# Hybrid encoder step on one core: PSUM emptied one slot later by ScalarE and VectorE, experts picked two heads ahead in the sample tile, two token-row buffers

## The chip, the cores and the metric

The kernel is one launch on one NeuronCore of a Trainium2 chip. The metric is device time in microseconds. Before the change three runs gave a median of 4593.27 us (4581.66 to 4601.18). All data is float32.

## The reference, cut to what matters

One layer of a streaming encoder is computed for 1024 prompt tokens and 64 sample tokens that share all weights:

```python
h = rmsnorm(x, g_attn)
gq, gk, gv, gg, ga, fq, fk, fv, ff, mq, gates = split_cols(h @ w_in)   # 3608 columns, then 3*1024 gates
# three branches of width 512: gated linear attention, forgetting attention, memory attention
proj = einsum('nbtc,ncd->nbtd', stack([o_gla, o_fox, o_mem]), w_branch)
x = x + einsum('btnd,nbtd->btd', sigmoid(gates), proj) @ w_out
# channel mixer: 8 heads, 16 of 128*128 single-neuron experts each, for every token
h = rmsnorm(x, g_ffn)
s = einsum('thpc,hpkc->thpk', (h @ w_q), sub_keys)     # two sides of 128 scores per head
idx, top = the 16 best sums of (16 best of side 1) x (16 best of side 2)
a = gelu(einsum('thkd,td->thk', u_tab[idx], h));  w = softmax(top) * a
x = x + einsum('thk,thkd->td', w, v_tab[idx])
```

Each table row is 1024 floats; the kernel keeps `u` and `v` rows side by side (8 KB), so a token needs 8 x 16 rows of 8 KB.

## The kernel before, in words

Tokens lie in nine tiles: 0 to 7 are 128 prompt tokens each, tile 8 is the 64 sample tokens. The tiles form four groups, [0], [1, 2], [3, 4, 5] and [6, 7, 8]. There are two streams of work.

The *front* makes a group's scores. Its steps, in order: `in_prep` (norm and transposes), `in_unit` (projection: eight column chunks times the tiles of the group, 451 columns each), `mix`, `fox`, `past` (the three branches), `gate` (24 per group: eight output blocks times three branches; TensorE makes the gate's and the branch's product in the two banks of one of the three PSUM tiles PA, PB, PC, ScalarE takes the sigmoid, VectorE multiplies and adds), `out` (output projection, residual, second norm) and `sco` (four score chunks per tile, 512 columns). Projection units and score units use four PSUM banks in turn.

The *experts* stream consumes the scores. A prompt tile has 8 heads x 8 pairs of experts, the sample tile 8 heads x 4 pairs, since its 64 tokens fill the 128 partitions twice: 544 pairs, numbered 0 to 543. For one pair GpSimd issues two indirect DMAs of 128 rows x 8 KB into two of the eight slots of `ring`, three pairs ahead (`LEAD`). VectorE's `dot` multiplies the `u` halves with the token rows `h_cur` and sums (L1733). ScalarE's `weigh` makes gelu, weight and a diagonal matrix (L1414, L1417, L1422). TensorE adds diagonal x `v` half into `p_y` (L1250). For tiles 0 to 5 (`apart`) the second expert of a pair is added by VectorE's `values` instead (L1749), one pair later, when its weight is there. GpSimd may refill the slots of pair n-4 for pair n once that pair's TensorE and VectorE sums are done. `finish` adds `p_y` to the residual at the first pair of the next tile (L1760), and TensorE's first sum of that tile waits for it.

`pick` finds the 16 experts of a head in four pieces on VectorE: piece 0 the best of both sides (L1675 to L1679), 1 and 2 the best sums, 3 the table indices and softmax weights (L1719, L1723), with an exponential on ScalarE (L1406) beside pieces 2 and 3. At pairs 0 to 3 of head n the pieces of head n+1 run. Scores come by `load_sc` (L901) into two buffers, for head n+2 at the first pair of head n, behind `store_y` of the tile before (L924) on the sync queue. GpSimd waits for the index list of a head at its first pair (L1805 copies it for the sample tile).

`make_plan` writes one order by hand: a list of *slots*, each a pair of the current group with the front steps of the next group beside it, spread by estimated costs, all done 16 pairs before the group's end. Group 3's pairs have nothing beside them. TensorE and the sync queue do the front steps of a slot first and then the pair; ScalarE and VectorE do the pair first and then the front steps (`walk`). While group 0's pairs run, a slot often has two front steps. While group 2's pairs run, many slots have none: 14 of the 38 slots from the first `gate` of group 3 on.

Token rows come by `load_h` (L906, L908) into one buffer `h_cur`, after the last dot of the tile before.

Of the kernel before, what the change touches and what calls it, by code (L numbers as in the profile page):

```python
# [5 lines left out]
U32 = mybir.dt.uint32  # L6
# [5 lines left out]
D = 1024  # L12
# [451 lines left out]
def layer(nc, c, t_in, outs, dram, ctx):  # L464
# [78 lines left out]
    ring = c.ring  # L543
    h_cur = sb("h_cur", [128, D])
    diag = sb("diag", [128, RING, 128])
# [124 lines left out]
    def _(sp):  # L670
# [232 lines left out]
        def load_h(i):  # L903
            T = width_of(i)
            sp.wait_ge(s_spill[i % 2], 32 * (i // 2 + 1))
            sp.dma_start(h_cur[:T, :], h_sp[rows(i), :]).then_inc(s_hcur, 16)  # L906
            if i == TILES:
                sp.dma_start(h_cur[T:2 * T, :], h_sp[rows(i), :]).then_inc(s_hcur, 16)  # L908

# [16 lines left out]
        def pair(i, r, q):  # L926
            n = i * HEADS + r
            if q == 0:
                if r == 0 and i:
                    store_y(i - 1)  # L930
                if n + 2 < len(ALL_HEADS):
                    sp.wait_ge(s_sfree, n + 1)
                    load_sc(n + 2)
                if r == HEADS - 1 and i + 1 < NT:
                    load_x1(i + 1)
            if r == HEADS - 1 and q == pairs_of(i) - 1 and i + 1 < NT:
                sp.wait_ge(s_dot, pair_index(i, r, q) + 1)
                load_h(i + 1)

# [320 lines left out]
    def _(act):  # L1260
# [147 lines left out]
        def weigh(i, r, q):  # L1408
# [7 lines left out]
            for k in range(PAIR):  # L1416
                ins = nc.scalar.mul(wgt[:, c0 + k:c0 + k + 1], gel[:, c0 + k:c0 + k + 1],  # L1417
                                    gw[:, head % 2, c0 + k:c0 + k + 1])
            ins.then_inc(s_ae, 1)
# [8 lines left out]
        def pair(i, r, q):  # L1428
            n = i * HEADS + r
            if q == 0:  # L1430
                act.wait_ge(s_idx, n + 1)
                if i == TILES:
                    link(nc.scalar.copy(gw[SAMPLE_T:128, n % 2, 0:8], gw[0:SAMPLE_T, n % 2, 8:16]))
            weigh(i, r, q)
            if q == 2 and n + 1 < len(ALL_HEADS):
                soften(n + 1)

        walk({"in_prep": in_prep, "in_unit": in_unit_, "mix": mix, "fox": fox,
              "past": past, "gate": gate, "out": out_, "sco": sco_}, {"start": start, "pair": pair}, False)


    @block.vector
    def _(dve):
# [269 lines left out]
        def softmax_weights(n):  # L1713
            i, r = ALL_HEADS[n]
            T = width_of(i)
            if n:

                dve.wait_ge(s_diag, pair_index(*ALL_HEADS[n - 1], 0))
            nc.vector.scalar_tensor_tensor(out=idx[:T, n % 2, :], in0=isel[:T, 0, :], scalar=float(NK),  # L1719
                                           in1=isel[:T, 1, :], op0=ALU.mult, op1=ALU.add)  # L1720
            dve.wait_ge(s_ex, n + 1)
            linked(nc.vector.reciprocal(smx[:T, 2:3], smx[:T, 1:2]))
            nc.vector.tensor_scalar(out=gw[:T, n % 2, :], in0=ex[:T, :], scalar1=smx[:T, 2:3], scalar2=None,  # L1723
                                    op0=ALU.mult).then_inc(s_idx, 1)

        def dot(i, r, q):
# [3 lines left out]
            for k in range(PAIR):  # L1730
                j, turn = (n * PAIR + k) % RING, (n * PAIR + k) // RING
                dve.wait_ge(s_slot[j], 16 * (turn + 1))
                ins = nc.vector.tensor_tensor_reduce(  # L1733
                    out=ring[:, j, 0:D], in0=ring[:, j, 0:D], in1=h_cur[:, :], scale=1.0, scalar=0.0, op0=ALU.mult,
                    op1=ALU.add, accum_out=dots[:, q * PAIR + k:q * PAIR + k + 1])
# [54 lines left out]
        walk({"in_prep": in_prep, "in_unit": in_unit_, "mix": mix, "fox": fox,  # L1790
              "past": past, "gate": gate, "out": out_, "sco": sco_}, {"start": start, "pair": pair, "end": end}, False)


    @block.gpsimd
    def _(pool):
        n_copied = [0]

        def gather(n):
            i, r, q = ALL_PAIRS[n]
            head = i * HEADS + r  # L1800
            if q == 0:
# [111 lines left out]
```

## Time and profile before

| What | Value |
|---|---|
| median of 3 runs | 4593.27 us (4581.66 to 4601.18) |
| the profiled execution | 4590.58 us, its span 4588.9 us |
| TensorE busy, weight loads | 3432.5 us (75%), 1773.8 us (39%) |
| VectorE, ScalarE, GpSimd busy | 2800.5 us (61%), 1582.8 us (34%), 1189.3 us (26%) |
| indirect gathers | 1140.92 MB in queue q0, 63.3% of 16 DMA engines |
| all other DMA | 341.86 MB in q1, 20.4% |
| mean rate of the DMA engines | 324 GB/s |

The shares are means over stretches with different limits, so the table says little by itself. The first gather pair is multiplied at 418.8 us; before that lie the constants, the memory keys and group 0's front. From there on the 544 pairs and the front of groups 1 to 3 run side by side. A stretch is read by its own busy times, by TensorE's waits in it and by the share of time in which the DMA engines are busy.

### The profile page before, as it was taken

To read this page: it belongs to the slowest core of one execution; us is meant where nothing else is said; L and a number is where in the kernel's file an instruction comes from. 1 tells how busy PE (TensorE), PEld (TensorE's weight loads), DVE (VectorE), ACT (ScalarE), POOL (GpSimd) and SP (SyncE) were. 2 spreads that over 40 slices of the span, in tenths; PEclk is the share of its full clock that TensorE was granted. 3 is DMA by queue.
4 is the path that set the end of the run, shared out by engine and by line. 5 is a ranking of instruction groups with operands and counts; after the bars stand their busy time and mean duration, and the time that the engine had idled before them with its cause. 6 is when DMAs were issued, how large, how long until landed. Compare 5 with 4: busy or idle time off the path is not lost.

```text
span 4588.9 us, 33986 instructions
## 1 busy us (share of the span) xinstructions
PE 3432.5 (75%) x10219; PEld 1773.8 (39%) x10219; DVE 2800.5 (61%) x6048; ACT 1582.8 (34%) x3680; POOL 1189.3 (26%) x1122
## 2 busy tenths in 40 slices
PE   5775866995987769989598666658888767777755
PEld 4462445841444434544143444325443222223211
DVE  1113464548566756555876887756666876766665
ACT  1211253423225544432322554424432223333322
POOL 0001111113221212222333222232223444444422
PEclk8887977997987779999699777779989889999988
DMA  7467856889976787789999889788989999999966
GB/s 245 170 233 271 317 192 224 319 332 382 354 306 243 278 301 290 296 320 360 372 420 386 314 302 325 246 335 323 360 320 386 384 403 421 421 411 420 407 273 281
DMA packets 298493, 1484.95 MB, mean 324 GB/s; under 512 B 42741, under 2 KB 112373, under 8 KB 147717
## 3 DMA queue, kind: packets, MB, share of 16 engines
q0 software_dynamic: 156672, 1140.92, 63.3%
q1 hardware_dynamic: 141636, 341.86, 20.4%
q8 instruction: 81, 1.33, 0.1%
q14 instruction: 104, 0.84, 0.0%
HBM read 1415.59 MB, written 67.08 MB: 323 GB/s over the span
## 4 chain that ended last, share of the span: by engine, by line
PE 45%; DMA 18%; DVE 17%; issue 8%; ACT 7%; POOL 2%; SPq 1%; POOLq 0%; DVEq 0%; ACTq 0%
PE c_p_y L1250 12%; DMA c_ring<-in_uv,l_idx 11%; DVE c_ring L1733 7%; PE c_PB L982 4%; PE c_PC L982 4%; PE c_PA L1192 3%; PE c_PB L1237 3%; PE c_PA L1237 3%; PE c_PB L1192 2%; PE c_PC L1192 2%; DVE l_ysb L1749 2%; POOL c_ring L1814 2%; DMA c_area<-oT_sp 2%; PE c_PA L1220 2%; PE c_PB L1195 1%
## 5 line engine op out<-in xcount | busy, mean ns | idle before, releaser
L1814 POOL DMA_INDIRECT c_ring<-in_uv,l_idx x1088 | 1182.8, 1087 | 3245.8 <-DVE l_ysb L1749 1943.2
L1250 PE MATMUL c_p_y<-c_ring,l_diag 128*128 128x512 f32 (+1 forms) x2816 | 1551.1, 691 | 570.5 <-ACT l_diag L1422 553.6
L1733 DVE CUSTOM_DVE_ANT_0 c_ring<-c_ring,l_h_cur 128x1024 f32<-128x1024 f32 x1088 | 1298.5, 1220 | 373.3 <-DMA c_ring<-in_uv,l_idx 319.4
L1250 PEld LDWEIGHTS c_p_y<-c_ring,l_diag 128*128 128x128 f32 (+1 forms) x2816 | 556.5, 209 | 1379.5 <-ACT l_diag L1422 764.1
L1414 ACT ACTIVATE l_gel<-l_dots 128x2 f32<-128x2 f32 x544 | 110.7, 204 | 1608.4 <-DVE l_dots L1733 1607.1
L1749 DVE SCALAR_TENSOR_TENSOR l_ysb<-c_ring,l_wgt,l_ysb 128x1024 f32<-128x1024 f32 x384 | 491.7, 1281 | 1.0 <-ACT l_diag L1422 1.0
L1414 ACT ACT_TABLE_LOAD x208 | 266.9, 1283 | 50.1 <-DVE l_dots L1733 46.7
L1417 ACT ACTIVATE l_wgt<-l_gel,l_gw 128x1 f32<-128x1 f32 x1088 | 261.2, 287 | 17.8
L1422 ACT ACTIVATE l_diag<-c_ident,l_wgt 128x128 f32<-128x128 f32 x640 | 242.9, 398 | 16.7
L982 PE MATMUL c_PB<-c_area 128*128 128x451 f32 (+1 forms) x576 | 226.1, 546 | 2.8 <-DMA c_area<-in_w_in 2.8
L982 PE MATMUL c_PC<-c_area 128*128 128x451 f32 (+1 forms) x576 | 224.4, 542 | 3.8 <-DMA c_area<-in_w_in 3.8
L1192 PE MATMUL c_PA<-c_area 128*128 128x128 f32 (+3 forms) x512 | 135.5, 422 | 114.9 <-DMA c_area<-oT_sp 112.8
L1633 DVE TENSOR_TENSOR c_area<-c_area,c_PA 128x128 f32<-128x128 f32 (+3 forms) x32 | 14.0, 437 | 235.2 <-ACT c_area L1371 235.2
L1192 PEld LDWEIGHTS c_PA<-c_area 128*128 128x128 f32 x512 | 96.1, 208 | 158.5 <-issue 130.3
L982 PEld LDWEIGHTS c_PB<-c_area 128*128 128x128 f32 (+1 forms) x576 | 106.3, 186 | 122.1 <-issue 117.6
L982 PEld LDWEIGHTS c_PC<-c_area 128*128 128x128 f32 (+1 forms) x576 | 105.1, 183 | 121.1 <-issue 114.9
L1132 PE MATMUL c_PC<-c_ident,c_area 128*128 128x128 f32 (+2 forms) x328 | 67.8, 323 | 99.1 <-ACT c_area L1358 55.1
L1237 PE MATMUL c_PA<-c_area 128*128 128x512 f32 (+1 forms) x288 | 130.3, 607 | 1.9 <-ACT c_area L1380 1.9
L1237 PE MATMUL c_PB<-c_area 128*128 128x512 f32 (+1 forms) x288 | 128.3, 599 | 2.6 <-DMA c_area<-rw_sp 2.6
L1192 PE MATMUL c_PC<-c_area 128*128 128x128 f32 (+3 forms) x512 | 126.8, 402 | 0.0
L1192 PE MATMUL c_PB<-c_area 128*128 128x128 f32 (+3 forms) x512 | 123.8, 395 | 0.0
L1132 PEld LDWEIGHTS c_PC<-c_ident,c_area 128*128 128x128 f32 (+2 forms) x328 | 45.2, 167 | 161.1 <-ACT c_area L1358 74.1
(284 smaller groups left out, 3728.9 us busy)
## 6 DMA issues: line engine op xcount, KB each, us to landing
c_area<-in_w_gb SPq DMA_DIRECT2D x32, 2304.0 KB, 11.6
c_area<-in_w_in SPq DMA_DIRECT2D x32, 1804.0 KB, 9.3
c_area<-rw_sp SPq DMA_DIRECT2D x16, 2048.0 KB, 10.3
c_ring<-in_uv,l_idx POOLq DMA_INDIRECT x1088, 9.4
c_area<-in_w_out SPq DMA_DIRECT2D x8, 2048.0 KB, 10.4
proj<-c_area SPq DMA_DIRECT2D x64, 225.5 KB, 7.7
c_area<-proj SPq DMA_DIRECT2D x8, 1288.0 KB, 5.8
c_ring<-in_w_qT SPq DMA_DIRECT2D x16, 512.0 KB, 7.5
```

Of the source, the lines that this page charges most:

```text
L982: ins = mm_(banks[2 + u % 4][:T, :PW], hT_in[:, dt, j * 128:j * 128 + T], w[:, dt * PW:(dt + 1) * PW], start=dt == 0, stop=dt == DT - 1)
L1132: ins = tr_(PC[:widths[b], (b % 4) * 128:(b % 4) * 128 + T], prob[h % 2][:T, b * 128:b * 128 + widths[b]], c.ident[:T, :T])
L1192: mm_(ps[:, 0:N], w[:, at:at + 128], g_hT[:, e, 0:N], start=e == 0, stop=e == DT - 1)
L1220: ins = mm_((PA, PB)[j % 2][:T, half * 512:(half + 1) * 512], mixT[:, dt, j * 128:j * 128 + T], w[:, dt * 512:(dt + 1) * 512], start=dt == ...
L1237: ins = mm_(banks[v % 4][:T, :], hT_out[:, dt, j * 128:j * 128 + T], w[:, dt * 512:(dt + 1) * 512], start=dt == 0, stop=dt == DT - 1)
L1250: ins = mm_(p_y[:T, e * 512:(e + 1) * 512], diag[:, j, :T], ring[:, j, D + e * 512:D + (e + 1) * 512], start=r == 0 and q == 0 and k == 0, ...
L1414: a_(gel[:, c0:c0 + PAIR], dots[:, c0:c0 + PAIR], ACT.Gelu).then_inc(s_ae, 1)
L1417: ins = nc.scalar.mul(wgt[:, c0 + k:c0 + k + 1], gel[:, c0 + k:c0 + k + 1], gw[:, head % 2, c0 + k:c0 + k + 1])
L1422: ins = nc.scalar.mul(diag[:, (n * PAIR + k) % RING, :T], unit[:, :T], wgt[:, c0 + k:c0 + k + 1])
L1733: ins = nc.vector.tensor_tensor_reduce(out=ring[:, j, 0:D], in0=ring[:, j, 0:D], in1=h_cur[:, :], scale=1.0, scalar=0.0, op0=ALU.mult, op1 ...
L1749: nc.vector.scalar_tensor_tensor(out=y[:T, :], in0=ring[:T, j, D:2 * D], scalar=wgt[:T, col:col + 1], in1=y[:T, :], op0=ALU.mult, op1=ALU. ...
L1814: nc.gpsimd.indirect_dma_start(out=ring[:, j, :], out_offset=None, in_=t_in["uv"][:, :], in_offset=bass.IndirectOffsetOnAxis(ap=idx[:, hea ...
```

## The change: what it does

- A second walk, `trail`, is used by ScalarE and VectorE. Steps of the kinds `in_unit`, `gate` and `sco` that stand in a slot are held back until the pair of the next slot is done. A step of another kind first flushes what is held. TensorE, GpSimd and the sync queue keep `walk`.
- `pick_at` says what is picked where: prompt heads as before (head n+1 at pairs 0 to 3 of head n), in the last prompt head (63) heads 64 and 65, and in sample head n head n+2.
- `idx` and `gw` have three buffers, and the wait ahead of writing them looks one head further back.
- `h_cur` has two buffers; `load_h` for tile i+1 moves from the end of tile i to the first pair of its last head, behind `load_x1`, and waits for the first dots of tile i instead of its last.

```diff
+def pick_at(i, r, q):
+    n = i * HEADS + r
+    if i == TILES:
+        n += 2
+    elif n == TILES * HEADS - 1:
+        n += 1 + q // 4
+    else:
+        n += 1
+        if q >= 4:
+            return None, None
+    return (n, q % 4) if n < len(ALL_HEADS) else (None, None)
...
-    h_cur = sb("h_cur", [128, D])
+    h_cur = [sb(f"h_cur{k}", [128, D]) for k in range(2)]
...
-    idx = sb("idx", [128, 2, TOPK], U32)
-    gw = sb("gw", [128, 2, TOPK])
+    idx = sb("idx", [128, 3, TOPK], U32)
+    gw = sb("gw", [128, 3, TOPK])
...
+    def trail(front, experts):
+        left = []
+        for expert, beside in PLAN:
+            if expert and expert[0] in experts:
+                experts[expert[0]](*expert[1:])
+            for step in left:
+                front[step[0]](*step[1:])
+            left = []
+            for step in beside:
+                if step[0] in ("in_unit", "gate", "sco") and expert:
+                    left.append(step)
+                elif step[0] in front:
+                    for old in left:
+                        front[old[0]](*old[1:])
+                    left = []
+                    front[step[0]](*step[1:])
...
         def load_h(i):
             T = width_of(i)
+            if i >= 2:
+                sp.wait_ge(s_dot, pair_index(i - 1, 0, 0))
             sp.wait_ge(s_spill[i % 2], 32 * (i // 2 + 1))
-            sp.dma_start(h_cur[:T, :], h_sp[rows(i), :]).then_inc(s_hcur, 16)
+            sp.dma_start(h_cur[i % 2][:T, :], h_sp[rows(i), :]).then_inc(s_hcur, 16)
...
                 if r == HEADS - 1 and i + 1 < NT:
                     load_x1(i + 1)
-            if r == HEADS - 1 and q == pairs_of(i) - 1 and i + 1 < NT:
-                sp.wait_ge(s_dot, pair_index(i, r, q) + 1)
-                load_h(i + 1)
+                    load_h(i + 1)
...
             weigh(i, r, q)
-            if q == 2 and n + 1 < len(ALL_HEADS):
-                soften(n + 1)
+            head, piece = pick_at(i, r, q)
+            if piece == 2:
+                soften(head)
...
-            if n:
-                dve.wait_ge(s_diag, pair_index(*ALL_HEADS[n - 1], 0))
+            if n >= 3:
+                dve.wait_ge(s_diag, pair_index(*ALL_HEADS[n - 2], 0))
...
-            pick(i * HEADS + r + 1, q)
+            pick(*pick_at(i, r, q))
```

On ScalarE and VectorE `walk(..., False)` becomes `trail(...)`. Every `head % 2` and `n % 2` that picks a buffer of `idx` or `gw` becomes `% 3`.

## Rows read from the trace of the kernel before

**Rows 1.** The page, DMA queues: packets, MB, share of 16 engines' span.

```profile
q0 software_dynamic: 156672, 1140.92, 63.3%
```

**Rows 2.** Stretches: start:end us, length, engines' busy us, granted clock, DMA share, GB/s.

```profile
1151.10:1336.10 185.00, 185.00 (x477) 89.74 (x475) 107.89 (x217) 38.65 (x113) 47.10 (x46) 1.00 0.92 355
...
1725.00:1986.20 261.20, 240.29 (x668) 130.86 (x668) 157.53 (x323) 108.48 (x198) 58.02 (x58) 0.95 0.78 300
...
2293.70:2521.60 227.90, 211.67 (x524) 89.97 (x523) 167.28 (x336) 55.49 (x168) 83.75 (x70) 1.00 0.99 403
...
3098.70:3381.30 282.60, 235.93 (x702) 139.89 (x701) 192.63 (x382) 122.25 (x238) 75.44 (x74) 0.92 0.87 340
...
3477.10:3611.20 134.10, 124.10 (x272) 48.17 (x271) 93.01 (x181) 30.54 (x94) 47.58 (x41) 0.97 0.95 377
...
3694.90:4025.30 330.40, 244.92 (x512) 95.60 (x512) 227.06 (x546) 111.79 (x352) 139.78 (x128) 0.96 1.01 416
4025.30:4354.90 329.60, 247.93 (x512) 97.33 (x512) 225.29 (x545) 112.01 (x353) 138.19 (x129) 0.95 1.01 414
4354.90:4584.30 229.40, 133.76 (x256) 37.10 (x256) 137.82 (x381) 62.76 (x195) 62.94 (x65) 0.82 0.71 281
```

**Rows 3.** TensorE's waits, gates of group 2 (1725 to 1986): us, times, longest.

```profile
PE c_p_y L1250 <- ACT l_diag L1422: 20.9, 6, 3.7
```

**Rows 4.** The same, gates of group 3 (3099 to 3381).

```profile
PE c_p_y L1250 <- ACT l_diag L1422: 46.7, 14, 3.7
```

**Rows 5.** The same, scores of group 3 (3477 to 3611).

```profile
PE c_p_y L1250 <- ACT l_diag L1422: 10.0, 4, 2.6
```

**Rows 6.** Timeline of group 3's gates: start us, duration us, engine, line, [idle before].

```profile
3151.35 1.88 PE L1250 MATMUL c_p_y<-c_ring,l_diag 128*128 128x512 f32 x4
...
3151.55 0.44 ACT L1371 ACTIVATE c_area<-c_PC 128x320 f32<-128x320 f32 x1 [1.73 <-PE c_PC L1195]
...
3153.14 1.22 DVE L1733 CUSTOM_DVE_ANT_0 c_ring<-c_ring,l_h_cur 128x1024 f32<-128x1024 f32 x1
...
3171.53 3.68 PE L1250 MATMUL c_p_y<-c_ring,l_diag 128*128 128x512 f32 x4 [2.93 <-ACT l_diag L1422]
```

**Rows 7.** Timeline of TensorE at the end of tile 7.

```profile
4336.29 3.70 PE L1250 MATMUL c_p_y<-c_ring,l_diag 128*128 128x512 f32 x8 [1.27 <-ACT l_diag L1422]
4341.25 3.70 PE L1250 MATMUL c_p_y<-c_ring,l_diag 128*128 128x512 f32 x8 [1.26 <-ACT l_diag L1422]
```

**Rows 8.** Waits of all engines in the sample tile (4355 to 4584).

```profile
POOL l_idx L1805 <- DVE l_gw L1723: 126.6, 7, 22.5
...
DVE c_ring L1733 <- DMA l_h_cur<-h_sp: 10.4, 1, 10.4
```

**Rows 9.** Timeline of GpSimd and VectorE at the second sample head.

```profile
4379.83 0.18 POOL L1805 COPY l_idx<-l_idx 64x8 uint32<-64x8 uint32 x1 [22.49 <-DVE l_gw L1723]
4380.54 0.97 POOL L1814 DMA_INDIRECT c_ring<-in_uv,l_idx  x1 [0.53 <-POOL l_idx L1805]
...
4386.21 1.23 DVE L1733 CUSTOM_DVE_ANT_0 c_ring<-c_ring,l_h_cur 128x1024 f32<-128x1024 f32 x1 [6.45 <-DMA c_ring<-in_uv,l_idx]
```

**Rows 10.** All dots (L1733): what VectorE's idle time before them waited for.

```profile
  DMA l_h_cur<-h_sp: 46.4, 7
```

**Rows 11.** The same, tiles 6 and 7 alone.

```profile
  DMA l_h_cur<-h_sp: 14.6, 2
```

**Rows 12.** Sync queue at the start of the sample tile.

```profile
4363.59 0.34 SPq L924 DMA_DIRECT2D out_y<-l_ysb  x1
```

**Rows 13.** Loads of scores (L901), all tiles.

```profile
DMA to landing us min/median/max: 2.6/7.9/21.4
```

**Rows 14.** VectorE in the sample tile's first pair: start of piece 0, next dot.

```profile
4363.48 0.28 DVE L1675 MAX8 l_v<-l_sc 64x8 f32<-64x128 f32 x1
...
4366.82 1.23 DVE L1733 CUSTOM_DVE_ANT_0 c_ring<-c_ring,l_h_cur 128x1024 f32<-128x1024 f32 x1
```

**Rows 15.** TensorE's waits, scores of group 2 (2066 to 2175).

```profile
PE c_p_y L1250 <- ACT l_diag L1422: 2.6, 1, 2.6
```

More of the change, by code:

```diff
@@ L904, in load_h @@
             T = width_of(i)
+            if i >= 2:
+                sp.wait_ge(s_dot, pair_index(i - 1, 0, 0))
             sp.wait_ge(s_spill[i % 2], 32 * (i // 2 + 1))
-            sp.dma_start(h_cur[:T, :], h_sp[rows(i), :]).then_inc(s_hcur, 16)
+            sp.dma_start(h_cur[i % 2][:T, :], h_sp[rows(i), :]).then_inc(s_hcur, 16)
             if i == TILES:
-                sp.dma_start(h_cur[T:2 * T, :], h_sp[rows(i), :]).then_inc(s_hcur, 16)
+                sp.dma_start(h_cur[i % 2][T:2 * T, :], h_sp[rows(i), :]).then_inc(s_hcur, 16)
         def load_x1(i):
@@ L1417, in weigh @@
                 ins = nc.scalar.mul(wgt[:, c0 + k:c0 + k + 1], gel[:, c0 + k:c0 + k + 1],
-                                    gw[:, head % 2, c0 + k:c0 + k + 1])
+                                    gw[:, head % 3, c0 + k:c0 + k + 1])
             ins.then_inc(s_ae, 1)
@@ L1432, in pair @@
                 if i == TILES:
-                    link(nc.scalar.copy(gw[SAMPLE_T:128, n % 2, 0:8], gw[0:SAMPLE_T, n % 2, 8:16]))
+                    link(nc.scalar.copy(gw[SAMPLE_T:128, n % 3, 0:8], gw[0:SAMPLE_T, n % 3, 8:16]))
             weigh(i, r, q)
-            if q == 2 and n + 1 < len(ALL_HEADS):
-                soften(n + 1)
-        walk({"in_prep": in_prep, "in_unit": in_unit_, "mix": mix, "fox": fox,
-              "past": past, "gate": gate, "out": out_, "sco": sco_}, {"start": start, "pair": pair}, False)
+            head, piece = pick_at(i, r, q)
+            if piece == 2:
+                soften(head)
+        trail({"in_prep": in_prep, "in_unit": in_unit_, "mix": mix, "fox": fox,
+               "past": past, "gate": gate, "out": out_, "sco": sco_}, {"start": start, "pair": pair})
     @block.vector
@@ L1715, in softmax_weights @@
             T = width_of(i)
[L1716 to L1719 removed]
+            if n >= 3:
+                dve.wait_ge(s_diag, pair_index(*ALL_HEADS[n - 2], 0))
+            nc.vector.scalar_tensor_tensor(out=idx[:T, n % 3, :], in0=isel[:T, 0, :], scalar=float(NK),
                                            in1=isel[:T, 1, :], op0=ALU.mult, op1=ALU.add)
@@ L1722, in softmax_weights @@
             linked(nc.vector.reciprocal(smx[:T, 2:3], smx[:T, 1:2]))
-            nc.vector.tensor_scalar(out=gw[:T, n % 2, :], in0=ex[:T, :], scalar1=smx[:T, 2:3], scalar2=None,
+            nc.vector.tensor_scalar(out=gw[:T, n % 3, :], in0=ex[:T, :], scalar1=smx[:T, 2:3], scalar2=None,
                                     op0=ALU.mult).then_inc(s_idx, 1)
@@ L1733, in dot @@
                 ins = nc.vector.tensor_tensor_reduce(
-                    out=ring[:, j, 0:D], in0=ring[:, j, 0:D], in1=h_cur[:, :], scale=1.0, scalar=0.0, op0=ALU.mult,
+                    out=ring[:, j, 0:D], in0=ring[:, j, 0:D], in1=h_cur[i % 2][:, :], scale=1.0, scalar=0.0, op0=ALU.mult,
                     op1=ALU.add, accum_out=dots[:, q * PAIR + k:q * PAIR + k + 1])
@@ L1784, in pair @@
                 finish(i - 1)
-            pick(i * HEADS + r + 1, q)
+            pick(*pick_at(i, r, q))
         def end():
             finish(NT - 1)
-        walk({"in_prep": in_prep, "in_unit": in_unit_, "mix": mix, "fox": fox,
-              "past": past, "gate": gate, "out": out_, "sco": sco_}, {"start": start, "pair": pair, "end": end}, False)
+        trail({"in_prep": in_prep, "in_unit": in_unit_, "mix": mix, "fox": fox,
+               "past": past, "gate": gate, "out": out_, "sco": sco_}, {"start": start, "pair": pair, "end": end})
     @block.gpsimd
@@ L1804, in gather @@
                     n_copied[0] += 1
-                    pool.tensor_copy(idx[SAMPLE_T:128, head % 2, 0:8], idx[0:SAMPLE_T, head % 2, 8:16])\
+                    pool.tensor_copy(idx[SAMPLE_T:128, head % 3, 0:8], idx[0:SAMPLE_T, head % 3, 8:16])\
                         .then_inc(s_idx2, 1)
@@ L1815, in gather @@
                     out=ring[:, j, :], out_offset=None, in_=t_in["uv"][:, :],
-                    in_offset=bass.IndirectOffsetOnAxis(ap=idx[:, head % 2, col:col + 1], axis=0)
+                    in_offset=bass.IndirectOffsetOnAxis(ap=idx[:, head % 3, col:col + 1], axis=0)
                 ).then_inc(s_slot[j], 16)
```

2 lines of the change are left out of this document (removed).

## The prediction

> **What bounds the kernel now.** I read the table of stretches first, then TensorE's waits inside each stretch, then timelines where a wait repeats. The span has three kinds of stretch, and the change meets each differently.
>
> *TensorE-bound.* In group 2's projection (1151 to 1336 us) TensorE is busy 185.00 of 185.00 us at a full granted clock [rows 2]. The front step of a slot lies between two expert sums and covers the whole chain dot, weigh, diagonal. Emptying PSUM earlier or later gives nothing there. Group 1's projection and gates look the same.
>
> *Front with empty slots.* In group 3's gates (3099 to 3381) TensorE is busy 235.93 of 282.60 us, and its only wait is for the diagonal, 14 times, 46.7 us [rows 2, 4]. Fourteen is the number of slots there without a front step. The timeline shows why. ScalarE starts the sigmoid at 3151.55, when TensorE has left the gate for the pair's sum; VectorE multiplies after it and can start the next dot only at 3153.14 [rows 6]. If the next slot has a gate, that is hidden behind it. If it is empty, TensorE stands for 3 to 3.7 us, and the sum after the gap takes 3.68 us where it takes 1.88 back to back [rows 6]. Group 2's gates have 6 such waits, 20.9 us [rows 3]; group 3's scores have 4, 10.0 us [rows 5].
>
> *DMA-bound.* In tiles 6 and 7 the DMA engines are busy at share 1.01, with 416 and 414 GB/s [rows 2], and expert sums start 4.96 us apart [rows 7]. Two gathers of 1140.92/1088 = 1.049 MB [rows 1] each 4.97 us are 422 GB/s. Group 3's projection, at 0.99, is DMA-bound as well [rows 2].
>
> The sample tile is none of the three: 229.4 us for 32 pairs, 7.17 a pair, at a DMA share of 0.71, with TensorE and VectorE busy 134 and 138 us [rows 2]. There GpSimd waits 7 times, 126.6 us, for the index list [rows 8]: piece 3 of the next head is done in the last pair of this one, so no gather can be issued three pairs ahead. The ring runs dry, and the next dot waits 6.45 us for its first gather [rows 9]. The start of the tile adds 10.4 us for `h_cur` [rows 8].
>
> **The change part by part.** The sum is made against the profiled execution, 4590.6 us, of which the span is 4588.9; it lies 2.7 us under the median of the runs shown.
>
> A, *sample picks two ahead, with the switch to tile 8.* Every sample head then has its list before its first gather's turn, and the gathers can follow each other at the rate of rows 7: 32 x 4.97 = 159 us. Can the engines follow? TensorE needs 133.76/32 = 4.2 us a pair, VectorE 137.82/32 = 4.3 [rows 2], both under 4.97, VectorE with little room. One new stall: in the first sample pair piece 0 of head 66 needs scores whose load the sync queue issues behind `store_y` of tile 7, and that waits for `finish`, which VectorE does just before this piece. (Before, head 65 was picked here and its scores had long been in.) The store is issued when finish ends [rows 12], the load behind it lands 7.9 us later by the median [rows 13]. Behind the waiting VectorE stand the dots of pairs 513 on, and behind them TensorE and GpSimd. The ring is three pairs ahead, so the stall is not paid whole: 7.9 + 3.3 for the piece [rows 14] against one spacing of 4.97 leaves about 6. After that `load_sc` is two heads ahead. So the tile takes 165 us in place of 229.4: **-64**. Bounds: -70 (no stall), -25 (VectorE's order costs 6 us a pair, 32 x 6.4).
>
> B, *token rows in two buffers.* Seven dots waited for `h_cur`, 46.4 us [rows 10]. The one of 10.4 is in A; tiles 6 and 7 have 14.6 us [rows 11]. The gathers of that moment are landed or under way, so the ring stands still for nearly all of the wait, and the time counts because the stretch is DMA-bound: -13. What is late next is `finish`, which holds TensorE's first sum of a tile some 2 us; the ring covers that. The other four (21.4 us) lie where a front runs. Two of them, tiles 1 and 3, stand ahead of `in_prep`, which VectorE does behind the dot and TensorE waits for; the other two are partly covered. I take 14 of the 21.4. Together **-27**, bounds -10 and -36. The loads themselves stay 0.5 MB each, moved some 7 pairs earlier on the sync queue, behind `load_x1`; their wait for the dots of the tile's first pair is long met, as is the spill's.
>
> C, *gates of group 2.* ScalarE and VectorE do pair n+1 while TensorE still makes the gate of slot n, so in an empty slot its diagonal is ready and both sums run back to back. Gone are the 20.9 us and, 6 times, 3.68 - 1.88 us of slow sums: **-32**. DMA share is 0.78 there, so nothing stands in the way. Bounds: -21 and -32.
>
> D, *gates of group 3.* By the same count 46.7 + 14 x 1.5 = 68 us (the gaps differ, I take 1.5). But DMA share is 0.87 already. At the 0.99 of the projection stretch 282.6 us cannot become less than 248: **-34**. Bounds: -10 and -68.
>
> E, *scores and projections elsewhere.* Group 3's scores: share 0.95, so 134.1 x (1 - 0.95/0.99) = 5; group 2's scores have one gap of 2.6 [rows 15], 3. Group 3's projection: 0, the DMA holds it. **-8**, bounds 0 and -13.
>
> What the held steps cost: a PSUM bank stays full one slot longer. TensorE's next use of it is three gates or four units later. In group 1, with two gates a slot, gate u+3 needs the multiply of gate u, which VectorE does in the slot between behind dot, values and piece: 2.4 us, an add about as long as one dot, at most 3.3, and sigmoid and multiply, under 9 us. A gate takes (240 - 28 x 1.9)/24 = 7.8 us in group 2 [rows 2], so some 5.2 for group 1's 256 columns in place of 384, and two of them with a sum make 12 us until TensorE is at that gate. The cost is nothing; if that cover went, see the third rival. Stores of projections and scores follow their evacuation and move up to a slot later; the weight load behind them on the sync queue has more than ten us to spare. Table loads on ScalarE keep their alternation. The wait for `s_diag` moves back a head: 0.
>
> Sum: 4590.6 - 64 - 27 - 32 - 34 - 8 = 4425.6; with the median 2.7 higher, **4428 us**.
>
> **A rule against it.** The rows give 414 to 416 GB/s over 660 us [rows 2]. The Trainium skill (DMA: Bandwidth & Descriptors, section Bandwidth) says that between HBM and SBUF the HBM side binds, at about 358 GB/s for a core. By that an expert pair would take 5.9 us and the sample tile 188, and D and E would vanish. The traces of tiles 6 and 7 disagree, so it has a small chance below, as the fourth rival.
>
> **The rivals.**
> 1. *The DMA takes back what the gates give.* D and E are 0 and C is only 21: 4590.6 - 112 = 4479, with the median 4481. For: 0.87 and 0.95 are means, and weight loads of 2 MB come in bursts. Against: 0.99 is reached beside the projection.
> 2. *The sample tile goes from the index wait to VectorE's order.* Pieces lie in all four pairs of every head there, the dots need 2.4 us, and VectorE is the tightest after the DMA: A is 25, time 4467. For: 4.3 of 4.97 us without semaphores. Against: 4.3 of 4.97 leaves 13%, and the ring evens out long and short pieces.
> 3. *Slower: PSUM is given back too late.* Place: the 48 gate slots of groups 2 and 3. If a gate found its tile still full, TensorE would wait for the next pair's dots (2.4), a piece (3.3) [rows 14] and the sigmoid (0.44) [rows 6], 6.2 us; 48 x 6.2 = 298, so 4726. It decides from the point where the gather of pair n+1 lands after TensorE has used all three tiles, since the evacuation now stands behind that dot; 27 such waits eat the whole gain. Against: three gates are 19 us or more, and the ring is three pairs ahead.
> 4. *The gathers fall to the rate beside weight loads,* 355 GB/s as in 1151 to 1336 [rows 2], once the front gives them no pauses: 5.9 us a pair, A 35, D and E 0: 4500.
> 5. *More than forecast:* D is not held by the DMA, and the tile switches give all: 4390.
>
> **How the numbers follow.** Forecast 0.62 (4405 to 4452); rival 1 0.13, rival 2 0.08, rival 3 0.05, rival 4 0.03, rival 5 0.09. The range reaches to rivals 1 and 2 and the near side of 5: 4398 to 4485. This kernel's measurement tells a change from none at about 0.5%, 23 us. Only rival 3 and a change that stalls somewhere unseen end slower: 0.05. Between lies 0.02, above 0.93.
>
> **What would show it.** In the profile after: GpSimd's wait for the index list gone in the sample tile, pairs there 4.97 us apart, one wait of VectorE for scores of some 7 us at its start; no wait for `h_cur`; TensorE's waits for the diagonal gone in group 2's gates and nearly gone in group 3's, whose DMA share rises to 0.97 or more; group 1's stretches as long as before. Wrong if TensorE waits at a gate for VectorE's multiply (rival 3), if the sample pairs stay above 6 us, or if group 3's gates keep their length.

## The result, and the profile after

The changed kernel takes 4445.71 us (median of three runs, 4437.1 to 4445.82) where the kernel before takes 4593.27: a ratio of 0.9683, 95% interval 0.9664 to 0.9702. Another set of five runs gave 0.9708 (0.9684 to 0.9732). Forecast was 4428 with a range of 4398 to 4485. The profiled execution took 4445.82 us, its span 4444.1, so the spans differ by 144.8 us.

The page first: line, engine, operation, busy us and mean ns, then idle time before it by what ended it.

```profile
q0 software_dynamic: 156672, 1140.92, 64.7%
...
L1284 PE MATMUL c_p_y<-c_ring,l_diag 128*128 128x512 f32 (+1 forms) x2816 | 1510.5, 676 | 451.5 <-ACT l_diag L1456 444.3
L1768 DVE CUSTOM_DVE_ANT_0 c_ring<-c_ring,l_h_cur 128x1024 f32<-128x1024 f32 x1088 | 1302.8, 1221 | 365.1 <-DMA c_ring<-in_uv,l_idx 356.6
```

The same bytes move, and there are as many dots as before. No dot waits for the token rows any more [rows 10]. The work is the same; what went is waits, and with them products at the low clock: TensorE was busy for 3432.5 us before and is for 3389.7 us now. Where the waits went, the table of stretches tells (columns as in [rows 2]; the lines of 1941, 3285 and 3522 are output projection of group 2, of group 3, and the last 16 pairs of group 2, which have nothing beside them):

```profile
1146.00:1331.00 185.00, 184.96 (x476) 89.69 (x474) 112.83 (x229) 40.18 (x117) 52.10 (x46) 1.00 0.93 358
1713.20:1941.00 227.80, 227.77 (x668) 126.54 (x666) 159.14 (x328) 110.59 (x200) 69.01 (x58) 1.00 0.87 339
1941.00:2033.60 92.60, 66.55 (x152) 30.16 (x152) 40.47 (x78) 24.01 (x50) 16.27 (x16) 0.87 0.75 289
2256.20:2476.40 220.20, 214.19 (x525) 91.92 (x525) 171.62 (x341) 56.22 (x172) 80.69 (x70) 0.98 1.01 419
3052.30:3285.20 232.90, 217.78 (x701) 133.35 (x699) 182.17 (x363) 113.89 (x225) 75.98 (x74) 0.99 0.98 399
3285.20:3396.70 111.50, 75.37 (x169) 31.02 (x170) 68.46 (x144) 34.54 (x75) 25.88 (x25) 0.85 0.84 329
3396.70:3522.30 125.60, 121.14 (x274) 48.36 (x273) 96.24 (x187) 31.90 (x98) 47.02 (x41) 0.98 0.99 397
3522.30:3606.50 84.20, 46.63 (x65) 14.83 (x63) 73.16 (x146) 22.21 (x68) 38.29 (x32) 0.78 1.00 405
3606.50:3934.40 327.90, 242.80 (x512) 94.55 (x512) 227.41 (x548) 112.00 (x353) 135.26 (x128) 0.98 1.01 420
3934.40:4267.00 332.60, 243.88 (x513) 95.30 (x512) 234.42 (x582) 115.03 (x358) 138.77 (x129) 0.97 1.01 411
4267.00:4439.50 172.50, 124.35 (x256) 34.76 (x256) 126.71 (x341) 59.61 (x190) 67.23 (x65) 0.92 0.90 370
```

Set against [rows 2] and against the lengths of the other stretches of the kernel before, which are cut at the same expert sums:

| stretch | before | after | difference | forecast |
|---|---|---|---|---|
| sample tile | 229.4 | 172.5 | -57 | -64 |
| tiles 6 and 7 | 660.0 | 660.5 | 0 | -13 |
| last 16 pairs of groups 0, 1 with `in_prep` of the next | 234.4 | 229.5 | -5 | up to -14 |
| gates of group 2 | 261.2 | 227.8 | -33 | -32 |
| gates of group 3 | 282.6 | 232.9 | -50 | -34 |
| projection of group 3 | 227.9 | 220.2 | -8 | 0 |
| scores of groups 2 and 3 | 242.6 | 231.3 | -11 | -8 |
| output projections of groups 2 and 3 | 176.0 | 204.1 | **+28** | 0 |
| the rest (start, group 1's front, branches) | | | -9 | 0 |

The last row has no cause that a run shows: cut at the same sums, the branches of group 3 alone take between 569 and 584 us in the kernels of this document, whatever was changed.

Group 1's gates (141.5 us) and group 2's projection (185.0) are unchanged to a tenth. The -5 of the third row does not come from the token rows: the kernel with the held steps alone has it too (229.3 us, x1), and so has the changed kernel without the second buffer (228.8, x7).

TensorE's waits, gates of group 3; in group 2's gates it has none at all [rows 3, 4]:

```profile
PE c_p_y L1284 <- ACT l_diag L1456: 15.1, 7, 4.1
```

The timeline of ScalarE, VectorE and TensorE in one slot without a gate shows the new order, and why a small wait is left:

```profile
3217.59 0.49 DVE L1672 TENSOR_TENSOR c_area<-c_area 128x320 f32<-128x320 f32 x1
...
3218.02 1.88 PE L1284 MATMUL c_p_y<-c_ring,l_diag 128*128 128x512 f32 x4
3218.12 1.23 DVE L1768 CUSTOM_DVE_ANT_0 c_ring<-c_ring,l_h_cur 128x1024 f32<-128x1024 f32 x1
...
3221.74 1.98 PE L1284 MATMUL c_p_y<-c_ring,l_diag 128*128 128x512 f32 x4 [1.84 <-ACT l_diag L1456]
...
3223.00 0.44 ACT L1405 ACTIVATE c_area<-c_PC 128x320 f32<-128x320 f32 x1
```

The dot now starts with the sum of the pair before it (3218.12), not behind the sigmoid of the gate; that sigmoid comes at 3223.00, behind the pair. The sum waits 1.84 us and takes 1.98, where it waited 2.93 and took 3.68 [rows 6]. Here VectorE came to the dot late because it was still at the last operation of the gate held one slot earlier (3217.59).

The longest wait of GpSimd in the sample tile, and the tile's start on VectorE and then on the sync queue:

```profile
POOL c_ring L1847 <- PE c_p_y L1284: 81.5, 27, 16.1
```

```profile
4266.99 1.23 DVE L1795 TENSOR_TENSOR l_ysb<-c_p_y,l_ysb 128x1024 f32<-128x1024 f32 x1 [0.29 <-PE c_p_y L1284]
...
4277.97 0.29 DVE L1710 MAX8 l_v<-l_sc 64x8 f32<-64x128 f32 x1 [9.75 <-DMA l_sc<-sc_sp]
...
4268.24 0.34 SPq L960 DMA_DIRECT2D out_y<-l_ysb  x1
4268.63 1.10 SPq L935 DMA_DIRECT2D l_sc<-sc_sp  x2
```

GpSimd's wait for the index list is gone [rows 8]; it now waits for free slots. The forecast stall for the scores of head 66 is there, 9.8 us. The DMA engines still have work while VectorE waits; they run low behind the wait (columns as above):

```profile
4272.00:4277.00 5.00, 0.00 (x0) 0.00 (x0) 0.00 (x0) 0.00 (x0) 1.90 (x2) 0.85 1.03 424
...
4282.00:4287.00 5.00, 1.89 (x3) 0.64 (x4) 4.90 (x15) 1.27 (x5) 0.00 (x0) 0.50 0.35 142
```

From 4297 to 4427 us they move 400 to 422 GB/s again, and the pairs run some 5.05 us apart.

The loss is in the output projections. TensorE's waits there, the first two lines from group 2 and the last two from group 3; the wait for `in_w_out` did not exist before in either:

```profile
PE c_PA L1254 <- DMA c_area<-in_w_out: 8.7, 1, 8.7
PE c_p_y L1284 <- ACT l_diag L1456: 8.4, 2, 7.4
...
PE c_p_y L1284 <- ACT l_diag L1456: 18.3, 4, 7.4
PE c_PA L1254 <- DMA c_area<-in_w_out: 13.1, 1, 13.1
```

The second half of `w_out` (2 MB) is issued when the last gate has been made (1939.29 and 3281.75 us) and landed 20.3 and 26.0 us later; before it had taken 10.4 us both times. In group 2 the time from its issue to its first product was 10.6 us before (1984.49 to 1995.05) and is 11.7 until TensorE comes to it now (1951.03), so the room did not shrink; the landing doubled. In group 3 the room went from 18.4 us to 13.0 as well. TensorE's timeline of group 2's output projection shows what the wait costs:

```profile
1942.18 7.13 PE L1254 MATMUL c_PA<-c_area 128*128 128x512 f32 x16 [1.21 <-DVE c_area L1674]
1949.15 1.88 PE L1284 MATMUL c_p_y<-c_ring,l_diag 128*128 128x512 f32 x4
1959.69 9.58 PE L1254 MATMUL c_PA<-c_area 128*128 128x512 f32 x16 [8.66 <-DMA c_area<-in_w_out]
```

Five-microsecond windows of the same place (columns as above):

```profile
1945.00:1950.00 5.00, 5.00 (x13) 2.14 (x12) 0.74 (x1) 0.69 (x3) 0.00 (x0) 1.00 1.04 424
...
1955.00:1960.00 5.00, 0.31 (x1) 0.34 (x2) 0.00 (x0) 0.00 (x0) 0.00 (x0) 0.50 1.04 426
1960.00:1965.00 5.00, 5.00 (x7) 2.00 (x7) 0.00 (x0) 0.00 (x0) 0.00 (x0) 0.53 0.54 222
```

The DMA engines are full (424 and 426 GB/s) while TensorE stands; its granted clock falls from 1.00 (2.4 GHz) to 0.50 (1.2 GHz) in the wait, and the product that follows takes 9.58 us in place of 7.13. A wait of 8.7 us has cost 11 (8.7 + 9.58 - 7.13).

### The profile page after: what moved, and what is told of

Its sections match the earlier page's. It is cut to its first block, busy times and chain, and to the rows that moved or that the text cites. A ratio compares the mean times of both kernels' runs of the same rounds, so it can differ in the third digit from the quotient of the medians.

```text
span 4444.1 us, 33979 instructions
## 1 busy us (share of the span) xinstructions
PE 3389.7 (76%) x10219; PEld 1759.7 (40%) x10219; DVE 2805.9 (63%) x6048; ACT 1582.2 (36%) x3679; POOL 1216.8 (27%) x1122
## 4 chain that ended last, share of the span: by engine, by line
PE 40%; DMA 24%; DVE 18%; ACT 6%; issue 6%; POOL 2%; SPq 1%; POOLq 0%; DVEq 0%; ACTq 0%
DMA c_ring<-in_uv,l_idx 17%; PE c_p_y L1284 11%; DVE c_ring L1768 7%; PE c_PB L1016 4%; PE c_PC L1016 4%; DVE l_ysb L1784 3%; PE c_PA L1271 2%; PE c_PA L1226 2%; PE c_PB L1271 2%; PE c_PB L1226 2%; PE c_PC L1226 2%; DMA c_area<-oT_sp 2%; POOL c_ring L1847 2%; PE c_PA L1254 1%; DMA c_area<-in_w_out 1%
## 5 line engine op out<-in xcount | busy, mean ns | idle before, releaser
L1847 POOL DMA_INDIRECT c_ring<-in_uv,l_idx x1088 | 1210.0, 1112 | 3203.8 <-PE c_p_y L1284 1400.0
L1284 PE MATMUL c_p_y<-c_ring,l_diag 128*128 128x512 f32 (+1 forms) x2816 | 1510.5, 676 | 451.5 <-ACT l_diag L1456 444.3
L1451 ACT ACTIVATE l_wgt<-l_gel,l_gw 128x1 f32<-128x1 f32 x1088 | 261.2, 287 | 17.9
L1271 PE MATMUL c_PA<-c_area 128*128 128x512 f32 (+1 forms) x288 | 130.3, 607 | 1.9 <-ACT c_area L1414 1.9
L1254 PE MATMUL c_PA<-c_area 128*128 128x512 f32 (+1 forms) x192 | 91.3, 632 | 24.9 <-DMA c_area<-in_w_out 21.8
```

The lines of the kernel that those rows point to most:

```text
L1254: ins = mm_((PA, PB)[j % 2][:T, half * 512:(half + 1) * 512], mixT[:, dt, j * 128:j * 128 + T], w[:, dt * 512:(dt + 1) * 512], start=dt == ...
L1271: ins = mm_(banks[v % 4][:T, :], hT_out[:, dt, j * 128:j * 128 + T], w[:, dt * 512:(dt + 1) * 512], start=dt == 0, stop=dt == DT - 1)
L1284: ins = mm_(p_y[:T, e * 512:(e + 1) * 512], diag[:, j, :T], ring[:, j, D + e * 512:D + (e + 1) * 512], start=r == 0 and q == 0 and k == 0, ...
L1847: nc.gpsimd.indirect_dma_start(out=ring[:, j, :], out_offset=None, in_=t_in["uv"][:, :], in_offset=bass.IndirectOffsetOnAxis(ap=idx[:, hea ...
```

## The experiments

Theory: the change is the sum of three separate gains and one loss. Holding the steps takes waits out of the gates of groups 2 and 3; picking ahead brings the sample tile to the rate of the gathers; the second token-row buffer gives next to nothing, because its waits lay where the DMA engines had work anyway; and behind the faster gates the second load of `w_out` comes too late. The rival in each case stands in the expectation. All ratios are to the kernel before on the same chip; stretches are cut as above.

### x0_after_again: the changed kernel once more

No edit. 

> The changed kernel again, on the chip of the three that follow, to compare them with. Both theories: 4446 us, within 8.

Measured: 4450.9 us, 0.9708 (0.9684 to 0.9732). Sample tile 173.7, output projections 89.3 and 112.2 (80.2 and 95.8 before), tiles 6 and 7 662.1 us. The give-back repeats.

### x1_trail_only: the held steps alone

```diff
# before.py, on ScalarE and VectorE
-        walk({...}, {...}, False)
+        trail({...}, {...})
```

> The kernel before with the held evacuation alone (no picks two ahead, one token-row buffer). Theory: the gates of groups 2 and 3 lose the waits for the diagonal (28 + 5 and 50 us), projection and scores of groups 2 and 3 give 19, and 28 us come back as waits for the second output weight, whose load takes 20 to 26 us behind gathers in place of 10.4: 4519 us. Rival: the longer output stretches of the changed kernel have another cause (the moved token-row load); then this kernel keeps the whole gain of the held steps and lies near 4491 us, with the output stretches as before.

Measured: 4502.22 us, 0.9813 (0.9793 to 0.9834). Gates of groups 2 and 3, cut at the same sums as above:

```profile
1711.10:1938.90 227.80, 227.78 (x668) 126.55 (x667) 159.10 (x328) 110.62 (x200) 67.61 (x58) 1.00 0.88 341
...
3054.50:3291.00 236.50, 216.50 (x701) 132.21 (x699) 182.03 (x363) 113.70 (x225) 74.68 (x73) 0.99 0.97 393
```

They took 261.2 and 282.6 us before. Scores of group 3 take 125.9 us, the output projections 89.0 and 111.3, the sample tile 230.1, unchanged. The total lies between the two forecasts (4519 and 4491) and decides nothing; the stretches do: the gates' gain and the output stretches' loss both come with `trail` alone.

### x2_pick_only: picking ahead in the sample tile alone

```diff
# before.py
+def pick_at(i, r, q): ...            # as in the change
-    idx = sb("idx", [128, 2, TOPK], U32)
+    idx = sb("idx", [128, 3, TOPK], U32)   # gw too
```

> The kernel before with the picks two ahead in the sample tile and three buffers of indices and weights alone. Theory: the sample tile goes from 229 to 173 us, the stall for the scores of head 66 and the wait for the token rows lie partly beside each other: 4538 us. Rival: the gain needs the second token-row buffer too; then the tile stays above 185 us and the time above 4548 us.

Measured: 4536.1 us, 0.9903 (0.9878 to 0.9928). The sample tile takes 180.9 us, so its gain does not need the second token-row buffer. The gates of groups 2 and 3, the output projections and tiles 6 and 7 (330.6 and 330.7) are as before, to within a us or so.

### x3_hcur_only: two token-row buffers alone

```diff
# before.py
+    h_cur = [sb(f"h_cur{k}", [128, D]) for k in range(2)]
...
                 if r == HEADS - 1 and i + 1 < NT:
                     load_x1(i + 1)
+                    load_h(i + 1)
```

> The kernel before with two token-row buffers alone. Theory: in tiles 6 and 7 the waits for the rows (14.6 us) were covered, since the DMA engines had gathers and loads to move all the while, and they give nothing; tiles 1 and 3 give some 6 us each at the norm steps, the sample tile up to 10: 4573 us. Rival (the prediction's step B): every wait for rows in a DMA-bound stretch counts, tiles 6 and 7 become 13 us shorter together: 4556 us.

Measured: 4580.95 us, 0.9991 (0.9981 to 1.0). All seven waits for `h_cur` are gone, 46.4 us of them, and the kernel is some 4 us faster by the ratio, 9 at most by its interval. Both forecasts (4573 and 4556) were too low. Stretches of this kernel (last 16 pairs of group 0, `in_prep` of group 2, then tiles 6 and 7):

```profile
1033.20:1123.00 89.80, 49.21 (x65) 15.84 (x64) 76.08 (x157) 23.30 (x72) 37.36 (x32) 0.74 1.00 395
1123.00:1147.90 24.90, 11.24 (x34) 7.08 (x34) 20.28 (x49) 15.33 (x28) 3.75 (x4) 0.64 0.87 349
...
3688.90:4018.00 329.10, 246.74 (x513) 96.39 (x512) 227.16 (x546) 111.93 (x353) 140.18 (x128) 0.96 1.01 418
4018.00:4349.40 331.40, 245.81 (x513) 96.00 (x512) 225.83 (x545) 112.01 (x354) 138.96 (x129) 0.96 1.01 414
```

`in_prep` got shorter (30.6 us before, 24.9 here; group 3's 34.6 and 28.0), but the 16 pairs ahead of it, at a DMA share of 1.00, got longer: 85.1 and 84.1 us before, 89.8 and 89.9 here. The token rows now travel there. What the tile switch gains the tail pays, all but 1 us of each. Tiles 6 and 7 are 660.5 us against 660.0. The sample tile is 225.3 us against 229.4: of its wait of 10.4 us, 4 came back.

### x7_no_hcur: the changed kernel with one token-row buffer

The edit of x3 taken back out of the changed kernel.

```diff
# after.py
-    h_cur = [sb(f"h_cur{k}", [128, D]) for k in range(2)]
+    h_cur = sb("h_cur", [128, D])
...
-                    load_h(i + 1)
+            if r == HEADS - 1 and q == pairs_of(i) - 1 and i + 1 < NT:
+                sp.wait_ge(s_dot, pair_index(i, r, q) + 1)
+                load_h(i + 1)
```

> The changed kernel with one token-row buffer as before, loaded after the last dot of a tile. Theory: tiles 6 and 7 keep their 660 us together; tiles 1 and 3 lose 6 us each; at the sample tile the load of rows and the load of scores lie one behind the other: 4461 us. Rival: 27 us are lost as the prediction's step B says, 13 of them in tiles 6 and 7: 4473 us.

Measured: 4451.86 us, 0.9708 (0.9692 to 0.9724), below both forecasts (4461 and 4473) and the same as the changed kernel within the intervals. The last 16 pairs with `in_prep` sum to 228.8 us for groups 0 and 1 (229.5 in the changed kernel), so the 6 us expected at each of tiles 1 and 3 are not lost. Of the stretches that the second buffer can reach, only the sample tile differs: 181.7 us against 172.5 and 173.7.

### x10_more_bytes: more bytes in tiles 6 and 7

```diff
# after.py, sync queue, pair(i, r, q)
+            if i in (6, 7) and q in (2, 6):
+                u = 2 * (n - 6 * HEADS) + q // 4
+                if u:
+                    sp.wait_ge(s_more, 16 * u)
+                sp.dma_start(more[:, :], x1[rows(i), :]).then_inc(s_more, 16)
```

> The changed kernel with 16 more loads of 128 rows x 4 KB (0.524 MB) in each of tiles 6 and 7, on the sync queue, into a buffer that nobody reads: 8.4 MB more a tile. Nothing waits for them. Theory: tiles 6 and 7 last as long as their bytes take, so removing the two waits for the token rows could not shorten them; then each tile grows by 8.4 MB / 0.415 MB per us = 20 us, the two from 660 to about 700 us, and the sample tile and everything before stay as they are. Rival: they are set by the chain of the pairs (GpSimd's refill behind TensorE's and VectorE's sums), with idle time in the DMA engines that the share of 1.01 hides; then the extra loads fit in and the two tiles stay within 5 us of 660.

Measured (one run): 4495.23 us. Tiles 6, 7 and 8 of this kernel:

```profile
3609.80:3961.20 351.40, 255.10 (x512) 99.81 (x512) 228.47 (x548) 112.02 (x353) 134.83 (x129) 0.93 1.01 418
3961.20:4314.40 353.20, 255.37 (x512) 99.79 (x512) 234.35 (x581) 114.98 (x358) 134.68 (x129) 0.94 1.01 409
4314.40:4488.90 174.50, 120.39 (x257) 33.77 (x256) 127.11 (x341) 59.63 (x191) 64.87 (x65) 0.94 0.90 368
```

The two tiles grow from 660.5 to 704.6 us, 44 where 40 was expected, at the same rate, 418 and 409 GB/s (420 and 411 without them); the sample tile stays. Loads that nobody waits for lengthen the tiles by their bytes. This supports what x3 left as an inference: the tiles are bound by bytes, and removing a wait during which the bytes keep moving cannot shorten them.

### x4_scores_first: the score load ahead of the store of `y`

```diff
# after.py, sync queue, pair(i, r, q), q == 0
-                if r == 0 and i:
-                    store_y(i - 1)
                 if n + 2 < len(ALL_HEADS):
                     sp.wait_ge(s_sfree, n + 1)
                     load_sc(n + 2)
+                if r == 0 and i:
+                    store_y(i - 1)
```

> The changed kernel with the load of a head's scores issued ahead of the store of the finished tile on the sync queue. Theory: the 9.8 us for which VectorE waits for the scores of head 66 go, the gap of 13 us in TensorE's sums at the second sample pair goes with it, and the DMA engines win what they lost there, 8 us: 8 us under the changed kernel. Rival: the DMA engines had a backlog of gathers through that gap, as in tiles 6 and 7, and it moves the end by less than 2 us.

Measured: 4433.19 us, 0.9671 (0.9652 to 0.9689). VectorE's start of the sample tile:

```profile
4263.94 1.23 DVE L1795 TENSOR_TENSOR l_ysb<-c_p_y,l_ysb 128x1024 f32<-128x1024 f32 x1 [0.31 <-PE c_p_y L1284]
4265.09 0.28 DVE L1710 MAX8 l_v<-l_sc 64x8 f32<-64x128 f32 x1
```

No wait between `finish` and piece 0. The tile takes 165.4 us against 173.7 in the same set of runs, 5.17 a pair, as in tiles 6 and 7. That is the price of the stall: 8 us. The medians say 18 us; no stretch shows the other 10, and the five runs of x0 alone spread from 4439 to 4465.

### x5_gap: more room ahead of the second output step

```diff
-    steps += [(("out", g, p), 7.0) for p in range(2 * n + 1)]
+    steps += [(("out", g, p), 21.0 if p == 1 and g >= 2 else 7.0) for p in range(2 * n + 1)]
```

> The changed kernel with two pairs put between the first and the second output step of group 3 and one in group 2 (cost 21 for 7 of that step in the written order). Theory: the second output weight lands while TensorE does those pairs, so its waits of 8.7 and 13.1 us for it go; the pairs moved there are missing as fillers elsewhere, so 10 to 20 us are won. Rival: the weight is late because the DMA engines are the bound there, and the wait only moves to the pairs' gathers: time within 3 us of the changed kernel.

Measured: 4422.64 us, 0.9649 (0.963 to 0.9669). In group 2 the load of `w_out` landed after 9.2 us and TensorE does not wait for it; in group 3 it took 27.7 us and TensorE still waits once. The edit did not do it in group 2 by room: from issue to product are 12.2 us (1937.24 to 1949.44) against 11.7 in the changed kernel. What helped is the quick landing, and that comes with the new spread of the steps: it is 9.2 and 8.7 us in x6 and x9, which share it, and 16.4 and 16.5 in x1 and x4, which do not. The price of one output step changed the whole plan, so the run does not test room. Group 2's output projection on TensorE, and group 3's wait:

```profile
1939.04 7.13 PE L1254 MATMUL c_PA<-c_area 128*128 128x512 f32 x16
...
1949.44 7.03 PE L1254 MATMUL c_PA<-c_area 128*128 128x512 f32 x16
...
PE c_PA L1254 <- DMA c_area<-in_w_out: 8.4, 1, 8.4
```

The plan's cost spreads all steps of a group anew, so the stretches can't be compared one by one. From the first `mix` to the last slot that was an output step, group 2 takes 694.6 us (699.1 in x0), group 3 912.6 (920.0). The spans of the profiled executions say 16 us, the medians 28 with intervals of 9 each; more than expected, and part of it is the other spread of the steps, which this run does not separate.

### x6_both: x4 and x5 together

> The changed kernel with both, scores loaded first and the pairs between the first two output steps. Theory: both gains add, 18 to 28 us under the changed kernel. Rival: 0 to 5 us.

Measured: 4420.38 us, 0.9634 (0.9616 to 0.9651). The sample tile keeps its 165.4 us. Against x0 that is 31 us by the medians, 10 by the spans of the profiled executions, where 18 to 28 were expected. On top of x5 it is hardly more than that interval can tell; group 3 from `mix` to output took 919.9 us here, so x5's gain in group 3 did not repeat, group 2's 701.1 neither. What holds is the wait that went.

### x9_out_too: output steps held as well

```diff
# x6_both, trail
-                if step[0] in ("in_unit", "gate", "sco") and expert:
+                if step[0] in ("in_unit", "gate", "out", "sco") and expert:
```

> The changed kernel with the two edits of x6_both (score load ahead of the store of y; the second step of each output stretch planned at 21 instead of 7), and output-projection steps held back one slot on ScalarE and VectorE as well. Theory: the waits of TensorE for the diagonal in the output stretches (8.4 us twice in group 2's, 18.3 us four times in group 3's in the changed kernel) come from slots in which the evacuation of the output step stands ahead of the next dot, as in the gates before, so they go: 10 to 25 us off the two output stretches, the whole at 0.960 to 0.962 of before (x6_both 0.9634). Rival: the group's next step is the norm, which needs the held step, so the wait moves from the diagonal to VectorE's norm (before at L1656 and L1691, 7.8 and 3.9 us) and nothing is gained, 0.963 to 0.964.

Measured: 4397.22 us, 0.9592 (0.9573 to 0.9611), the fastest kernel here. Output projections of groups 2 and 3, cut at the same sums as above; the plan of x5 puts the first output step two or three slots earlier, ahead of these cuts, in x6 as here, so the stretches can be compared with x6 and not with the table:

```profile
1951.20:2021.30 70.10, 55.34 (x137) 25.43 (x137) 44.27 (x85) 25.09 (x53) 19.15 (x17) 0.90 0.91 373
3273.00:3364.60 91.60, 65.72 (x154) 27.02 (x154) 66.77 (x142) 31.99 (x73) 26.73 (x25) 0.85 0.99 384
```

and TensorE's waits in the second:

```profile
PE c_PC L1242 <- DVE c_area L1691: 10.8, 2, 8.6
PE c_PA L1254 <- DMA c_area<-in_w_out: 8.2, 1, 8.2
PE c_p_y L1284 <- ACT l_diag L1456: 6.9, 2, 5.7
```

The two stretches take 70.1 and 91.6 us against 75.6 and 106.4 in x6, 20 us less. Theory and rival are both partly met: in group 2 the wait for the diagonal is gone and the wait for VectorE's norm has grown to 14.8 us; in group 3 the diagonal keeps 6.9 us. The gain is larger than what was taken back.

## Why the prediction was right, and where it was not

The total is right: -148 us measured between the medians, -165 forecast, and the result lies in the range. That is partly luck, since the errors cancel: the forecast was too large by 22 us for the stretches of the token rows, 28 for the output projections and 7 for the sample tile, and too small by 16 for group 3's gates, 8 for its projection, 3 for the scores, 1 for group 2's gates and 9 for the rest.

**A, sample tile: right.** -57 where -64 stood. x2 alone gives 48.5 (229.4 to 180.9), and the `h_cur` wait, 8 to 9 us by x7, gives the rest. Two sizes were off. The stall cost 8 us (x4), I had taken 6; the load was issued at 4268.63 and VectorE went on at 4277.97, 9.3 us later, where I had put the median of 7.9. And a pair takes 5.05 to 5.17 us, not 4.97: I had taken one spacing of [rows 7], while 330.4 us for 64 pairs [rows 2] is 5.16. Besides its two gathers a tile moves its residual, token rows and scores, and with the DMA full these bytes count too.

**B, token rows: failed.** -27 forecast, about -2 in these stretches (x3: +0.5 in tiles 6 and 7, -2 in the last pairs with `in_prep`). The step that failed is "the ring stands still for nearly all of the wait, and the time counts because the stretch is DMA-bound". The conclusion is the wrong way round: if the stretch is bound by the DMA, then its engines are not idle in that wait. The kernel before shows it at the switch to tile 6, in the wait of VectorE and five-microsecond windows around it:

```profile
3697.72 1.23 DVE L1733 CUSTOM_DVE_ANT_0 c_ring<-c_ring,l_h_cur 128x1024 f32<-128x1024 f32 x1 [6.66 <-DMA l_h_cur<-h_sp]
```

```profile
3690.00:3695.00 5.00, 3.78 (x4) 1.18 (x4) 1.05 (x1) 0.97 (x4) 1.87 (x2) 0.54 1.01 424
3695.00:3700.00 5.00, 0.00 (x0) 0.00 (x0) 2.28 (x3) 0.00 (x0) 0.00 (x0) 0.50 1.02 428
3700.00:3705.00 5.00, 2.29 (x3) 1.18 (x4) 4.69 (x17) 1.38 (x5) 1.87 (x2) 0.50 0.77 252
```

The gathers under way fill the wait at 424 and 428 GB/s; only behind it comes a dip of 5 us, worth some 2 us of bytes, and x3, which has neither wait nor dip, is no faster over tiles 6 and 7. x10 shows it from the other side: +8.4 MB a tile is +22 us a tile. The sum in bytes would have told it ahead: 64 x 2.098 MB and 2 to 3 MB of other loads at 415 GB/s are some 330 us, the tile's length before and after. For tiles 1 and 3 I looked at the switch alone (it did get 6 and 7 us shorter in x3) and not at the tail in front of it, where the load was moved to and which the DMA binds.

**C, gates of group 2: right** to a microsecond (-33 for -32): no wait is left and the slow sums went with them; TensorE is busy for 227.77 of 227.8 us.

**D, gates of group 3: the mechanism right, the floor mis-sized.** -50 for -34. I had put the floor at 248 us, by busy share: 282.6 x 0.87 / 0.99. The share is the time that packets took, and it does not fix the rate: 0.99 stood beside 403 GB/s in group 3's projection before [rows 2] and stands beside 384 in the output projection of x9. By bytes the floor is 282.6 us x 340 GB/s = 96.1 MB, at 419 GB/s (the rate that the projection of group 3 reached) 229 us; measured are 232.9 at 399 GB/s. That stretch does not rest on the floor either: it is 217.8 us of TensorE's own work and the 7 waits of 15.1 us that remain. The gain is 31.6 us of waits and 18.2 of busy time, close to the slow sums of my count (14 x 1.5 = 21). The -8 in group 3's projection, forecast at 0, is the same error: its 0.99 was 403 GB/s, and the same bytes at 419 take 219 us (220.2 measured). Scores of group 3: by bytes 134.1 x 377/419 = 121 us, measured 125.6.

**E, scores: right in size,** -11 for -8.

**The cost of holding: right where I looked.** Group 1's gates and group 2's projection are unchanged and no gate waits for VectorE's multiply, so rival 3 falls. Wrong was the sentence that "the weight load behind them on the sync queue has more than ten us to spare". I had asked when it is issued, not how soon it is used nor what its landing would be behind gates without gaps: before, in group 2, it landed 0.2 us ahead of its use. The price is +28 us, 22 of it waits for `w_out` (8.7 and 13.1), and behind each a slowed product, 2.5 us more each time (9.58 and 9.59 in place of 7.13). The held steps also have a price of their own there, 1.2 and 0.8 us in which the first output product waits for VectorE's last gate. x1 shows that this comes with `trail`; x5 loses the wait in group 2, with a landing of 9.2 us and next to no more room. Why the same load took 9.2 us in x5 and 20.3 in the changed kernel, issued 2 us apart, is argued only: in the latter the engines were full for 25 us from 1935 on (393 to 426 GB/s), in x5 from 1940 on (403 to 427), with 322 in the five us before. So the loss is shown as a wait for a load that lands late; the cause of the late landing stays open.

**The rivals.** 1 (the DMA takes back what the gates give) did not occur in the gates, but its idea did, one stretch later. 2 fell: VectorE's order costs nothing, pairs reach 5.17 us. 4 fell: 419 GB/s beside group 3's projection, 399 beside its gates, 411 to 420 in tiles 6 and 7. The Trainium skill's figure of about 358 GB/s (DMA: Bandwidth & Descriptors, Bandwidth) is passed in all of these; the measurement decides. The same section says that each core gets about 358 with both cores of the pair streaming, and here one core runs the kernel. 5 was right in its first half, wrong in its second; its time should have read 4385 (34 and 9 us below 4428), not 4390.

**The parts add up:** x1, x2 and x3 save 1.87, 0.97 and 0.09%, together 2.93; the whole saves 2.92 in x0 and 3.17 in the first runs. Each of these has an interval of 0.1 to 0.25 on either side, so this is a coarse check: no large part is missing.

## What to carry to other kernels

Where the DMA engines stay full through a wait, as in tiles 6 and 7, removing it gains nothing: divide the bytes of the stretch by the rate that a full stretch reaches, and take a gain only down to that length, or to TensorE's own work if that is longer; a busy share of 0.87 says less than its GB/s. A transfer moved out of a visible wait lands in another stretch: ask what binds there. And when a stretch becomes shorter, look at the first load that is issued at its end: here it had landed 0.2 us ahead of its use, and behind the denser gates its landing time doubled, which no count of its room would have told.

## What the runs showed of the hardware

- With gathers of 8 KB rows the DMA engines moved 411 to 420 GB/s over the whole of tiles 6 and 7, up to 426 in five-microsecond windows, and 419 beside TensorE at 97% busy (2256 to 2476).
- A plain 2 MB load among these gathers landed after 9.2 and 27.7 us in one kernel (x5, groups 2 and 3) and after 20.3 and 26.0 in another (the changed one); by an estimate from the rate of the full stretches, 2 MB at 420 GB/s are 5 us. What decides between 9 and 27 is open.
- A wait of 8.7 us of TensorE took the granted clock to 0.50, and the five-microsecond window in which the next product begins (1960 to 1965) still had 0.53: the 16 matmuls took 9.58 us in place of 7.13.
